# Two weight slots moved in the order of a two-block kernel: one ahead of the mLSTM's scores, one to the SSD's sums

**Profiler page.** The page is one execution under the profiler, slowest core; times in us unless marked ns, Lnnn a source line. Parts: engine busy times, 40 slices in busy tenths (PEclk is TensorE's granted clock), DMA queues, the critical chain, the costliest instruction groups (busy, mean ns, idle before and its releaser), DMA issues. The chain is left out here.

```text
span 1188.9 us, 22504 instructions
## 1 busy us (share of the span) xinstructions
PE 1107.2 (93%) x9384; PEld 1048.4 (88%) x9384; DVE 757.5 (64%) x988; ACT 605.8 (51%) x784; POOL 0.2 (0%) x4
## 2 busy tenths in 40 slices
PE   6999999998999998979988899989998998999997
PEld 5988998978999997878987899989997998999996
DVE  7255667667555556687787444765555767767775
ACT  6454546436344336567554535546454546555454
POOL 0000000000000000000000000000000000000000
PEclk9999999999999998989999999999999999999999
DMA  7433434454455552443333133352443444455440
GB/s 289 170 107 108 178 137 150 176 204 160 178 182 198 185 178 105 145 175 113 136 140 111 72 134 127 131 177 107 149 171 142 165 179 170 178 193 187 185 177 36
DMA packets 26967, 184.39 MB, mean 155 GB/s; under 512 B 3064, under 2 KB 3592, under 8 KB 5128
## 3 DMA queue, kind: packets, MB, share of 16 engines
q1 hardware_dynamic: 26312, 181.38, 42.2%
q10 hardware_dynamic: 576, 1.85, 0.5%
HBM read 182.17 MB, written 1.05 MB: 154 GB/s over the span
## 5 line engine op out<-in xcount | busy, mean ns | idle before, releaser
L281 DVE TENSOR_TENSOR wlo<-raw,whi 128x2048 fp32r<-128x2048 f32 x170 | 388.8, 2291 | 240.8 <-ACT whi L274 235.9
L286 PE MATMUL pp<-XH,whi 128*128 128x256 f32 x1696 | 487.7, 288 | 19.2 <-DVE HF L986 12.4
L286 PE MATMUL pp<-XL,whi 128*128 128x256 f32 x1696 | 482.9, 285 | 0.0
L286 PE MATMUL pp<-XH,wlo 128*128 128x256 f32 x1696 | 482.7, 285 | 0.0
L274 ACT ACTIVATE whi<-raw 128x2048 fp32r<-128x2048 f32 x170 | 323.8, 1910 | 66.2 <-PE pp L286 48.4
L286 PEld LDWEIGHTS pp<-XH,whi 128*128 128x128 f32 x1696 | 328.4, 194 | 25.5 <-DVE HF L986 13.1
L286 PEld LDWEIGHTS pp<-XL,whi 128*128 128x128 f32 x1696 | 328.6, 194 | 0.8
L286 PEld LDWEIGHTS pp<-XH,wlo 128*128 128x128 f32 x1696 | 328.3, 194 | 0.0
L286 PE MATMUL pp<-Y,whi 128*128 128x256 f32 x480 | 87.2, 283 | 0.4 <-DVE HF L419 0.2
L1591 ACT ACTIVATE Y<-P 128x256 fp32r<-128x256 f32 x44 | 18.5, 419 | 132.7 <-DVE P L1624 132.7
L286 PEld LDWEIGHTS pp<-Y,whi 128*128 128x128 f32 x480 | 75.1, 192 | 0.9 <-DVE HF L419 0.4
(11 more groups left out here) (298 smaller groups left out, 1283.0 us busy)
## 6 DMA issues: line engine op xcount, KB each, us to landing
raw<-stream SPq DMA_DIRECT2D x170, 1024.0 KB, 4.8
P<-gains ACTq DMA_DIRECT2D x3, 512.0 KB, 3.3
X<-xt SPq DMA_DIRECT2D x2, 512.0 KB, 4.7
out<-P SPq DMA_DIRECT2D x4, 256.0 KB, 2.0
C<-consts SPq DMA_DIRECT2D x1, 345.5 KB, 11.7
P<-rows_w ACTq DMA_DIRECT2D x1, 272.0 KB, 2.7
U<-poolw SPq DMA_DIRECT2D x1, 256.0 KB, 10.5
PC<-cols SPq DMA_DIRECT2D x1, 177.0 KB, 5.5
```

Of the source, the lines that this page charges most:

```text
L281: dve.tensor_tensor(wlo[:, slot, :], raw[:, slot, :], whi[:, slot, :].bitcast(F32), ALU.subtract).then_inc(lo_ready, 1)
L286: done = pe.matmul(dst, a, b, start=first and n == 0, stop=last and n == 2, **kw)
```

**Old kernel.**

| what | value |
|---|---|
| time, median of 3 (lowest to highest) | 1191.17 us (1190.58 to 1191.62) |
| the profiled execution's own time / its span | 1190.71 us / 1188.9 us |
| TensorE busy | 1107.2 us, 93% of the span |
| VectorE busy | 757.5 us, 64% |
| ScalarE busy | 605.8 us, 51% |
| granted clock of TensorE, mean | 0.978 |
| granted clock, 679.0 to 692.4 us / 692.4 to 705.8 us | 0.75 / 1.00 |
| one pair in the chain of waits | 48 matmuls, 5.74 to 5.75 us |
| TensorE's wait before the first scores (L1230) | 3.0 us, once |
| TensorE's wait before the SSD's sums (L1392) | 3.2 us, once; the 16 matmuls then take 5.30 us |
| TensorE's waits for VectorE's evacuation (L404), 660 to 945 us | 3.2 us in 3 |

**Reference program.**

```python
# mLSTM, 4 heads
logD = jnp.where(tri, bh[..., :, None] - bh[..., None, :] + ih[..., None, :], NEG_BIG)
s = jnp.einsum('bthd,bshd->bhts', qc, kc) * jnp.exp(logD - m_t[..., None])
num = jnp.einsum('bhts,bshv->bthv', s, vc) + ...
h = num / jnp.swapaxes(denom, 1, 2)[..., None]
...
# SSD, 16 heads
L = jnp.exp(jnp.where(tri, cum[..., :, None] - cum[..., None, :], NEG_BIG))
y_intra = jnp.einsum('bhts,bshp->bthp', CB * L, xdt)
...
y_mb = rmsnorm_2(yz, mb_norm_g[l].reshape(MB_GROUPS, MB_W // MB_GROUPS))
```

**Modification.** TensorE runs two pairs instead of one before the mLSTM's first scores; ScalarE's and VectorE's code of the mLSTM stays as it is. In the SSD, all three engines leave out the slot of head 0 and take one at the end of the heads instead: TensorE before the matmuls of the sums, ScalarE before the squares, VectorE after the products with the gate.

```diff
@@ ssd_pe
                 spread_row(pe, bank(h % 2), h, True).then_inc(S("mb_decay"), 1)
-                st.go(1)
+                st.go(1 if h else 0)
...
                 i.then_inc(S("mb_o"), 1)
+        st.go(1)
         for t in range(8):
@@ block.tensor
         st.window(*W_MLSTM)
-        st.go(1)
+        st.go(2)
         wait_evac(pe, W_MLSTM[0] - 1)
         mlstm_pe(pe, st)
```

**Forecast.** TensorE was taken to set the pace; waits of 16.2 + 8.1 + 5.5 us and slowed pairs of 10.8 us, less savings of 5.7 and 5.0 us, gave +29.9 us, so 1221 us, range 1211 to 1227.

**After the run.** Change in run time: +2.6%.

| | before | after |
|---|---|---|
| time, median (lowest to highest) | 1190.95 us (1190.58 to 1191.62) | 1221.58 us (1220.0 to 1223.17) |
| ratio after / before, 95% interval | | 1.0257 (1.0244 to 1.027) |
| span of the profiled execution | 1188.9 us | 1218.2 us |
| TensorE busy | 1107.2 us | 1113.6 us |
| granted clock, mean | 0.978 | 0.969 |

The kernel became 30.6 us slower. The waits of TensorE from 660 to 980 us, by what was waited for (total us, times, longest), show where; of before, the same view had 3.2 us on L404, 1.6 us on L281, 3.0 us before L1230 and 3.2 us before L1392.

What follows compares the result with a forecast made beforehand.

Steps and rivals of the forecast that it cites:

- waits behind heads 0, 1, 2: mLSTM: TensorE wants the next pair at once and waits 5.4 us for its split after each head, 16.2 us.
- wait behind the last sums: mLSTM: the next pair needs its split and an evacuation, from 747.7 to 755.8: 8.1 us.
- wait behind the spread: mLSTM: the pair behind waits for VectorE's first half of the output and the split, 755.8 to 761.3: 5.5 us.
- slow pairs behind the first four waits: mLSTM: each of the first four waits is followed by a slowed pair, 2.7 us each, 10.8 us.
- saved before the first scores: mLSTM: a second pair in front fills 3.0 us of idling and spares 2.7 us of slowed work, 5.7 us.
- saved in the SSD: SSD: the moved pair fills 3.2 us before the sums and spares about 2 us of slow matmuls, 5 us.
- the SSD's change shifts nothing else: SSD: all three engines move alike, so no shift is expected beyond the 5 us saved.
- every later pair would come one place ahead of its split: mLSTM: only TensorE moves; ScalarE and VectorE still split two pairs per head, so every later pair comes one place earlier.
- the ring of weight buffers: Rival, pairs behind mLSTM waits: slow for a reason other than the clock; busy TensorE changes nothing, 1221 us or more.
- a clock that stays up: TensorE, mLSTM waits: if the clock stays up over them, the time is 1210 us instead of 1221.
- The other outcome that the forecast allowed for: mLSTM splits run far enough ahead that no pair waits; only the two savings stand, 1180.5 us; chance of faster 0.03.

**Why the prediction was right.**

The main cause: TensorE alone was sent one weight pair ahead in the mLSTM, while ScalarE and VectorE, which prepare each pair, kept their order. They start the split of a pair only behind the copy of a head's output, and TensorE now wanted that very pair next. It waited five times, 30.8 us together, and the pairs behind the waits lost 12.4 us at a lower granted clock; only 10.5 us were saved elsewhere. With this half of the change alone the kernel took 1224.67 us against 1190.33; with TensorE's extra pair kept, ScalarE and VectorE moved along, and the weights of each head's scores put ahead of its splits, it took 1184.66 us against 1190.96.

The forecast was 1221 us and the measured median 1221.58 us. Term by term (the sums are the row sums behind the last head; the spread is the matmuls that follow and spread each token's factor over the partitions):

| term of the sum | forecast | measured in the trace after |
|---|---|---|
| waits behind heads 0, 1, 2 | 3 x 5.4 = 16.2 us | 5.56 + 5.56 + 5.55 = 16.7 us |
| wait behind the last sums | 8.1 us | 8.3 us |
| wait behind the spread | 5.5 us | 5.8 us |
| slow pairs behind the first four waits | 4 x 2.7 = 10.8 us | 3 x 2.77 + 1.67 = 10.0 us |
| saved before the first scores | 5.7 us | 3.0 + (9.5 - 6.8) = 5.7 us |
| saved in the SSD | 5.0 us | 4.8 us |
| sum | +29.9 us | +30.3 us (time: +30.6 us) |

That the sum comes so close is in part luck. The forecast put the slow pair behind the fifth wait, the one behind the spread, at nothing and gave no reason: it took 8.2 us, 2.5 us more than a pair at full clock. Nor did it count that three waits for evacuations behind the spread, 0.70 + 1.56 + 0.98 = 3.2 us before, shrank to one of 0.5 us. The two nearly cancel. A new wait of 0.5 us behind the second scores is in no term either; with these three the sum is 30.3 + 2.5 - 2.7 + 0.5 = 30.6 us.

- That the stalls before the scores and before the sums could be filled was right, and it is no small gain: 10.5 us. The claim that the SSD's change shifts nothing else, because all three engines move alike, nearly holds: the SSD half alone took 0.998 of the time before (0.9968 to 0.9993), and its trace shows one new wait, 0.7 us. That is 0.8 to 3.8 us of time, less than the 5.0 us forecast, while the SSD's stretch shrank by 4.2 us in that trace and by 4.8 us in the trace after; why less of it shows in the time is open.
- That every later pair would come one place ahead of its split was right, and it is what outweighs the gain. The lengths could be read from the trace before, since nothing that the split waits for had been moved: 5.4 us from the copy of head 0's output to the end of the low part, hidden there behind one pair of 5.75 us.
- That each such wait would also cost a slow pair was right for three pairs at 2.8 us and too much for the fourth, which lost 1.7 us though its wait was the longest. That this is the clock and not the ring of weight buffers was tested: with TensorE kept busy by useless matmuls in the first four waits, the pairs behind heads 0 to 2 took 5.8 us instead of 8.5 at a granted clock of 1.00, and the time was 1211.07 us, where a clock that stays up had been put at 1210.
- The other outcome that the forecast allowed for, splits that run so far ahead that no pair waits, with 1180.5 us, did not come with this change. It came near when they were made to: 1184.66 us, with waits of at most 2.2 us for evacuations left over.
- Not foreseen when the remedy was tried: moving ScalarE and VectorE ahead by one pair is not enough by itself. That took 1201.86 us, because an evacuation then stood ahead of the next scores' weights (three waits of 1.8 us) and another behind the hand-over of the mLSTM's output (5.2 and 3.5 us).

**What to carry to other kernels.**

Where engines walk one stream by hand-written slots, a slot moved on the consumer alone takes from its lead over the producers everywhere behind it, so look at what the producers do between two slots and measure from there to the item's readiness: what a pair of work used to hide becomes a wait at each round. A stall that is worth filling is filled on all engines at once, and then the short results that others wait for (here the scores' weights) go ahead of the bulk work; in this kernel that turned a loss of 30.6 us into a gain of 6.3 us, the SSD's part included. Beside each wait of several microseconds that a change makes on TensorE, count the slow stretch behind it as a term of its own; here it was 12 us beside 31 us of waits.

**What the runs showed of the hardware that was not expected.**

The slow stretch behind a wait doesn't grow with the wait. In the kernel after the change, a pair behind 5.56 us of idle ran at a mean granted clock of 0.64; behind 8.32 us the next ran at 0.76. The stretches of the waits themselves show where the difference went: the clock was 0.95 over a wait of 5.56 us, but already 0.61 over the one of 8.32 us, so that more of the low clock fell where TensorE had nothing to run.

```profile
700.20:705.80 5.60, 0.11 (x1) 0.00 (x0) 2.37 (x2) 5.45 (x7) 0.00 (x0) 0.95 0.00 0
771.60:780.10 8.50, 0.18 (x2) 0.10 (x1) 6.04 (x15) 6.68 (x7) 0.00 (x0) 0.61 0.13 31
```

And the same wait may or may not be followed by a slow stretch: in the kernel with ScalarE and VectorE one pair ahead, TensorE waited 1.82 us twice before the scores, and the same two matmuls then took 0.94 us once and 0.70 us the other time, with the stretch from there to the end of the next pair at 0.80 and 1.00.

```profile
711.28 0.94 PE L1230 MATMUL pm<-P 128*128 128x256 f32 x2 [1.82 <-DVE P L1313]
...
730.26 0.70 PE L1230 MATMUL pm<-P 128*128 128x256 f32 x2 [1.82 <-DVE P L1313]
```

```profile
711.20:719.70 8.50, 8.42 (x55) 8.30 (x56) 2.22 (x2) 0.00 (x0) 0.00 (x0) 0.80 0.50 183
730.20:737.10 6.90, 6.84 (x55) 6.79 (x56) 2.20 (x2) 0.00 (x0) 0.00 (x0) 1.00 0.60 234
```

In the reordered kernel of 1184.66 us, waits of 2.2 and 1.9 us were followed by pairs at 1.00. So what a slow pair costs holds as a mean over several waits (here 2.5 us over five), not as a figure for one.
